# The samples' state update of eight recurrent heads as three products over row groups instead of two

**Profiler page.** One profiled execution on the slowest core, in us unless ns is written; L12 is line 12 of the kernel. 1 busy time (PEld: TensorE's weight loads), 2 busy tenths in 40 slices (PEclk: granted clock), 3 DMA queues, 4 the chain that ended last, 5 costly groups with the idle time before them and its releaser, 6 DMA issues.

```text
span 2822.0 us, 54038 instructions
## 1 busy us (share of the span) xinstructions
PE 2746.6 (97%) x19945; PEld 2704.6 (96%) x19945; DVE 1596.4 (57%) x2637; ACT 1165.8 (41%) x1508; POOL 382.6 (14%) x527
## 2 busy tenths in 40 slices
PE   8999999999999999999999997999999999999997
PEld 7999999899999999999999996999999999999996
DVE  7656665556554455655555557565554555455554
ACT  5544444334333333435554333544433344334432
POOL 1333333221000000060001450110000000000011
PEclk9999999999999999999999999999999999999998
DMA  6444444446545554445544531445555554555543
GB/s 176 125 128 122 129 137 122 124 141 159 141 140 141 146 146 141 132 137 144 140 136 134 144 92 35 126 138 147 147 148 148 149 149 141 144 155 148 145 139 93
DMA packets 739214, 382.97 MB, mean 136 GB/s; under 512 B 13561, under 2 KB 734757, under 8 KB 739141
## 3 DMA queue, kind: packets, MB, share of 16 engines
q1 hardware_dynamic: 722352, 365.34, 45.7%
q10 hardware_dynamic: 14228, 9.31, 1.1%
q0 software_dynamic: 2560, 7.29, 1.0%
HBM read 373.31 MB, written 8.57 MB: 135 GB/s over the span
## 4 chain that ended last, share of the span: by engine, by line
PE 86%; DVE 6%; issue 3%; ACT 3%; POOL 1%; ACTq 1%; DMA 0%; DVEq 0%; SPq 0%; POOLq 0%
PE banks L1540 28%; PE banks L1541 27%; PE banks L1542 27%; ACT wh L484 1%; DVE wl L991 1%; DVE SB L1210 1%; PE banks L1679 1%; PE banks L1687 1%; PE banks L1605 0%; DVE X L1227 0%; DVE CT L1157 0%; PE banks L1685 0%; POOL BX L408 0%; DVE m L1424 0%; DVE m L1422 0%
## 5 line engine op out<-in xcount | busy, mean ns | idle before, releaser
L991 DVE TENSOR_TENSOR wl<-raw,wh 128x1024 fp32r<-128x1024 f32 x708 | 895.2, 1265 | 931.0 <-ACT wh L484 930.3
L1540 PE MATMUL banks<-h,wh 128*128 128x336 f32 (+1 forms) x3648 | 1163.7, 319 | 9.2 <-DVE h L1001 3.6
L1541 PE MATMUL banks<-h,wh 128*128 128x336 f32 (+1 forms) x3648 | 1151.5, 316 | 0.0
L1542 PE MATMUL banks<-h,wl 128*128 128x336 f32 (+1 forms) x3648 | 1149.3, 315 | 0.0
L484 ACT ACTIVATE wh<-raw 128x1024 fp32r<-128x1024 f32 x708 | 748.7, 1058 | 950.0 <-PE banks L1542 936.5
L1540 PEld LDWEIGHTS banks<-h,wh 128*128 128x128 f32 x3648 | 688.8, 189 | 13.9 <-DVE h L1001 4.1
L1541 PEld LDWEIGHTS banks<-h,wh 128*128 128x128 f32 x3648 | 688.2, 189 | 3.3 <-issue 1.7
L1542 PEld LDWEIGHTS banks<-h,wl 128*128 128x128 f32 x3648 | 687.9, 189 | 0.0
L1540 PE MATMUL banks<-act,wh 128*128 128x336 f32 (+1 forms) x1888 | 599.2, 317 | 12.0 <-DVE GA L1091 3.2
L1541 PE MATMUL banks<-act,wh 128*128 128x336 f32 (+1 forms) x1888 | 595.5, 315 | 0.0
L1542 PE MATMUL banks<-act,wl 128*128 128x336 f32 (+1 forms) x1888 | 593.7, 314 | 0.0
(11 more groups left out here) (357 smaller groups left out, 1735.6 us busy)
## 6 DMA issues: line engine op xcount, KB each, us to landing
raw<-in_w_up SPq DMA_DIRECT2D x172, 512.0 KB, 4.0
raw<-in_w_gate SPq DMA_DIRECT2D x172, 512.0 KB, 3.9
raw<-in_w_down SPq DMA_DIRECT2D x160, 448.0 KB, 3.8
raw<-in_w_in_e SPq DMA_DIRECT2D x96, 512.0 KB, 3.8
raw<-in_w_out_e SPq DMA_DIRECT2D x32, 512.0 KB, 4.1
raw<-in_w_down SPq DMA_DIRECT2D x32, 512.0 KB, 4.1
raw<-in_w_in_c SPq DMA_DIRECT2D x16, 512.0 KB, 3.7
raw<-in_w_glu_v SPq DMA_DIRECT2D x16, 512.0 KB, 4.1
```

What stands on the lines that cost most here:

```text
L991: v.tensor_tensor(wl[:, j % RING, :], raw[:, j % RING, :], wh[:, j % RING, :].bitcast(F32), ALU.subtract) \
L1540: pe.matmul(out, whi, hi, start=first and k == 0, stop=False)
L1541: pe.matmul(out, whi, lo, start=False, stop=False)
L1542: ins = pe.matmul(out, wlo, hi, start=False, stop=last and k == kn - 1)
```

**Starting point.**

| what | value |
|---|---|
| median of 3 runs | 2833.07 us |
| the profiled execution | 2823.75 us, its span 2822.0 us |
| TensorE busy | 2746.6 us (97%) |
| VectorE, ScalarE, GpSimd busy | 1596.4, 1165.8, 382.6 us |
| chain that ended last, by engine | PE 86%, DVE 6%, issue 3%, ACT 3% |
| granted clock of TensorE, stretch 500.0 to 506.0 us | 1.00 |
| granted clock of TensorE, stretch 506.0 to 512.4 us | 0.54 |
| `TVM` product on GpSimd, L877, x8 | 1894 ns each |

**Computes.**

```python
# HGRN2 half of the even layer; prompt (16 meta + 256 tokens, chunks of 64) and 8 samples of 8 tokens
def gla_chunk(S0, q, logf, k, v):
    bcum = jnp.cumsum(logf, axis=1)
    diff = bcum[:, :, None] - bcum[:, None, :]
    decay = jnp.where(causal, jnp.exp(jnp.where(causal, diff, 0.0)), 0.0)
    attn = jnp.einsum('bthk,btshk,bshk->bhts', q, decay, k)
    o = jnp.einsum('bhts,bshv->bthv', attn, v) + jnp.einsum('bthk,bhkv->bthv', q * jnp.exp(bcum), S0)
    b_end = bcum[:, -1]
    kd = k * jnp.exp(b_end[:, None] - bcum)
    S = jnp.exp(b_end)[..., None] * S0 + jnp.einsum('bshk,bshv->bhkv', kd, v)   # the state update
    return S, o
...
    o = o * lax.rsqrt(jnp.mean(o * o, axis=-1, keepdims=True) + EPS)            # the attention output's norm
    o = o.reshape(B_, T, D_B) * gn.astype(F32) * jax.nn.silu(g.astype(F32))
...
# trunk, layer 0 of 2
z = h @ w_in_e[i]
xa, ga, q, fz, v, gb = jnp.split(z, EVEN_SPLIT_IDX, axis=-1)
...
out_b, S = hgrn2(q, fz, v, gb, b_S[i], lb_all[i], gn_b[i], is_prompt)
mix = jnp.concatenate([out_a, out_b], axis=-1) @ w_out_e[i]
...
x, fb = conv_ffn(x, f_conv[l], g_ffn[l], w_up[l], w_gate[l], conv_f_w[l], conv_f_b[l], w_down[l])
```

**Patch.** The product of the samples' state update, 80 rows by twice 512 columns, becomes three: rows 0 to 31 (samples 0 and 1) with 256 columns into `BM[0]`, rows 32 to 63 (samples 2 to 5) with 512 columns into `BM[1]`, and rows 64 to 79 (samples 6 and 7) with 256 columns into `BO`. `TVM` and its mask have four places instead of eight. Since `BO` held the attention output, ScalarE reads that output behind tile 0 instead of behind tile 1, and TensorE waits for this reading (`oo`) ahead of the update; with the last head it waits for `oinv`, too, the end of VectorE's reciprocal of the mean squares. The order of `BO`'s users behind it gets a wait for the eight state updates (`s_done`).

```diff
--- before.py
+++ after.py
@@ -213,12 +213,12 @@
             return out
 
         xin, rows = union(at_u, ("xin", [P, 3, D]), ("rows", [P, 9, P]))
-        (XA, CT, IG, AA, HH, GA, Q, FZ, V, GB, SB, K, FM, QF, W, OB, TK, TV, TVM, WR, SS, SR, FE, FT, AT, AX, EM, M8) = union(
+        (XA, CT, IG, AA, HH, GA, Q, FZ, V, GB, SB, K, FM, QF, W, OB, TK, TV, TVM, WR, SS, SR, FE, FT, AT, AX, EM, M4) = union(
             at_u, ("XA", [P, 363]), ("CT", [P, 363]), ("IG", [P, T]), ("AA", [P, T]), ("HH", [P, T]), ("GA", [P, T]),
             ("Q", [P, T]), ("FZ", [P, T]), ("V", [P, T]), ("GB", [P, T]), ("SB", [P, T]), ("K", [P, 3 * P]),
             ("FM", [P, T]), ("QF", [P, T]), ("W", [P, T]), ("OB", [P, T]), ("TK", [P, 3, P]), ("TV", [P, 3, P]),
-            ("TVM", [P, NS, P]), ("WR", [P, 2, P]), ("SS", [P, NS, P]), ("SR", [P, P]), ("FE", [P, NS]),
-            ("FT", [P, 368]), ("AT", [P, T]), ("AX", [P, P + 2 * CH]), ("EM", [P, 339]), ("M8", [P, NS]))
+            ("TVM", [P, NS // 2, P]), ("WR", [P, 2, P]), ("SS", [P, NS, P]), ("SR", [P, P]), ("FE", [P, NS]),
+            ("FT", [P, 368]), ("AT", [P, T]), ("AX", [P, P + 2 * CH]), ("EM", [P, 339]), ("M4", [P, NS // 2]))
         slot_bytes = 2 * T * 4
         sqj, tsq, tss, DG = union(0, ("sqj", [P, 3, 4, D // 4]), ("tsq", [P, 3, 4]), ("tss", [P, 4]), ("DG", [P, 3, P]))
         XC, RT = union(14 * slot_bytes, ("XC", [P, T]), ("RT", [P, T]))
@@ -540,6 +540,8 @@
                     round_tile(ph, i, j)
                     if ended:
                         end_of(i - 1, j)
+                    if ended and j == 0:
+                        output_taken(i - 1)
                     if j == 1:
                         e.wait_ge(evac, ph.group(i, 0) + 1 + BANK_CREDIT)
                         sc.activation(FM[:], FZ[:], ACT.Sigmoid).then_inc(sg, 1)
@@ -566,6 +568,11 @@
                         e.wait_ge(t_in, n)
                         sc.activation(RT[:], RT[:], ACT.Sqrt, scale=-1.0).then_inc(mu, 1)
 
+            def output_taken(i):
+                e.wait_ge(inter, i + 2)
+                sc.activation(OB[:], BO[:, 0:T], ACT.Copy)
+                sc.activation(W[:], BO[:, 0:T], ACT.Square).then_inc(oo, 1)
+
             def end_of(i, j):
 
                 n = i + 1
@@ -576,10 +583,7 @@
                     e.wait_ge(evac, ph.group(i, 5) + 1 + BANK_CREDIT)
                     sc.activation(GA[:], GA[:], ACT.Gelu_apprx_tanh).then_inc(ga, 1)
                 if j == 1:
-                    e.wait_ge(inter, n + 1)
-                    sc.activation(OB[:], BO[:, 0:T], ACT.Copy)
-                    sc.activation(W[:], BO[:, 0:T], ACT.Square).then_inc(oo, 1)
-                    e.wait_ge(u_ready, n)
+                    e.wait_ge(u_ready, i * 3 + 3)
                     e.wait_ge(s_out, i * 32 + 16)
                     sc.activation(SR[:], BA[0][:, 0:P], ACT.Copy).then_inc(sr_copied, 1)
                 if j == 2:
@@ -601,6 +605,8 @@
                 head(i, True)
             first = PH["wout"]
             for t, stages in enumerate(((0, 2), (1, 5), (6,), (), (), (), (), ())):
+                if t == 1:
+                    output_taken(HEADS - 1)
                 for j in stages:
                     end_of(HEADS - 1, j)
                 round_tile(first, t // 4, t % 4)
@@ -874,8 +880,8 @@
                 gp.tensor_tensor(K[:, 0:TP - CH], K[:, 0:TP - CH], decays(CH)[:, PCH - 1:PCH].to_broadcast([P, TP - CH]), ALU.mult)                     .then_inc(ks_end, 1)
                 st.need(ends)
                 e.wait_ge(tv_copied, n)
-                gp.tensor_tensor(TVM[0:80], TV[0:80, 2:3, :].to_broadcast([80, NS, P]),
-                                 M8[0:80].unsqueeze(2).to_broadcast([80, NS, P]), ALU.mult).then_inc(tvm, 1)
+                gp.tensor_tensor(TVM[0:80], TV[0:80, 2:3, :].to_broadcast([80, NS // 2, P]),
+                                 M4[0:80].unsqueeze(2).to_broadcast([80, NS // 2, P]), ALU.mult).then_inc(tvm, 1)
                 e.wait_ge(gates_read, n)
                 st.then(gp.tensor_tensor(IG[:], IG[:], XC[:], ALU.mult))
                 e.wait_ge(mu, n)
@@ -1025,8 +1031,10 @@
                 if w <= 8:
                     n3 = 40 // w if w < 8 else 1
                     v.tensor_copy(EM[:, at + 2 * n:at + 2 * n + n3], EM[:, at:at + n3])
-            v.tensor_reduce(M8[:], ident[:, CH:CH + NS * LS].rearrange("p (m w) -> p m w", w=LS), mybir.AxisListType.X, ALU.add) \
-                .then_inc(masks_made, 1)
+            for r0, u0 in ((0, 0), (32, 2), (64, 4)):
+                own = ident[r0:r0 + 32, CH + u0 * LS:CH + (u0 + 4) * LS].rearrange("p (m w) -> p m w", w=LS)
+                ins = v.tensor_reduce(M4[r0:r0 + 32], own, mybir.AxisListType.X, ALU.add)
+            ins.then_inc(masks_made, 1)
 
             def split_first(j):
                 e.wait_ge(rounded, j + 1)
@@ -1175,11 +1183,12 @@
 
             def chain(i):
 
-                e.wait_ge(u_ready, i + 1)
+                e.wait_ge(u_ready, 3 * i + 3)
                 e.wait_ge(inter, i + 2)
                 for u in range(NS):
+                    kv, at = (BM[0], u) if u < 2 else (BM[1], u - 2) if u < 6 else (BO, u - 6)
                     v.scalar_tensor_tensor(out=SS[:, u, :], in0=SS[:, u, :], scalar=FE[:, u:u + 1],
-                                           in1=BM[u // 4][:, u % 4 * P:(u % 4 + 1) * P], op0=ALU.mult, op1=ALU.add) \
+                                           in1=kv[:, at * P:(at + 1) * P], op0=ALU.mult, op1=ALU.add) \
                         .then_inc(s_done, 1)
 
             def end_of(i, j):
@@ -1681,16 +1690,21 @@
                 if j == 1:
                     e.wait_ge(tk_copied, n)
                     e.wait_ge(tvm, n)
+                    e.wait_ge(oo, n)
+                    if isinstance(i, int):
+                        e.wait_ge(oinv, n)
                     for k, rn in enumerate((P, P, CH)):
                         pe.matmul(BA[0][:, 0:P], TK[0:rn, k, :], TV[0:rn, k, :], start=k == 0, stop=k == 2)
-                    for b in range(2):
-                        ins = pe.matmul(BM[b][:], TK[0:80, 2, :], TVM[0:80, 4 * b:4 * b + 4, :].rearrange("p m v -> p (m v)"),
-                                        start=True, stop=True)
-                    ins.then_inc(u_ready, 1)
+                    for out, r0, rn, m0, mn in ((BM[0], 0, 32, 0, 2), (BM[1], 32, 32, 0, 4), (BO, 64, 16, 2, 2)):
+                        ins = pe.matmul(out[:, 0:mn * P], TK[r0:r0 + rn, 2, :],
+                                        TVM[r0:r0 + rn, m0:m0 + mn, :].rearrange("p m v -> p (m v)"), start=True, stop=True)
+                        ins.then_inc(u_ready, 1)
                 if j == 3:
                     e.wait_ge(sr_copied, n)
                 if j == 5:
                     e.wait_ge(oo, n)
+                    if not isinstance(i, int):
+                        e.wait_ge(s_done, n * NS + NS)
                     pe.matmul(BO[:, 0:T], ones[:], W[:], start=True, stop=True).then_inc(oms, 1)
 
             head(0, False)
```

**After the run.** About level: a run takes 0.46% less time than it did.

The changed kernel took 2813.6 us, the median of 6 runs (2811.39 to 2818.14), and the kernel before 2826.99 us, the median of 6 runs beside it (2825.59 to 2834.26). The ratio is 0.9954, with an interval of 0.9943 to 0.9964. A second series of both, with 12 and 17 runs, gave 2815.58 and 2824.28 us and a ratio of 0.9973 (0.9963 to 0.9983). One later execution of the kernel before, of 3839 us, and one of the kernel with all three products on the same rows, of 11715 us, stand far off and count in no ratio and no mean. So the change makes the kernel faster by 0.3 to 0.5%; the profile after has a span of 2812.4 us against 2822.0.

A forecast was written before the change was run, and what follows sets the result against it. TensorE was taken to set the pace in the heads, its saved time coming off the end. 6.2 us saved over 8 heads less 1.2 us of new waiting gave -5.0 us, so 2828 us, range 2819 to 2836.

The forecast's parts named there:

- the overlap of the three products: Samples' state update in the heads: products on different row groups and banks run side by side, 1.2 us against 1.9.
- The saving in a head: TensorE's state update: 0.7 us less in a head, at best 0.95; 6.2 us taken over 8 heads.
- the order of the records: State update: a product's second record waits for its first, the next product starts beside it: 0.24 + 0.48 + 0.48 us.
- The price of a record: State update: one record of 512 columns holds TensorE for about 0.48 us, the four old ones 1.9 us in a head.
- best case: State update: everything runs beside the 512 columns, saving 0.95 us in a head, 7.6 us over 8 heads.
- The new wait at the last head: End of the last head: TensorE waits once for the reciprocal, from 515.3 to 516.45, adding 1.2 us.
- The 4 us feared beside it: Behind the last head's wait: lower clock adds 4 us, within the 2839 us slow case; slower by over 0.3%: 0.08.
- The parts called free: In the loop ScalarE's earlier reading costs nothing; GpSimd's halved product, 0.95 us less in a head, is off the path.
- The forecast sum: Whole kernel: -6.2 us in the heads + 1.2 us of waiting = -5.0 us.

**Why the prediction was wrong in size.**

**The direction was right, and so was the overlap of the three products.** The forecast was 2828 us, 2819 to 2836, and within 0.3% of the kernel before as the likeliest outcome. The changed kernel took 2813.6 us beside 2827.0, 0.46% faster, and 2815.6 us beside 2824.3 in a second series, 0.27% faster. The reason given was that the three products, on different row groups, run side by side and that TensorE's time in a head comes off the end one for one. The test that decides it gave all three products the same rows, with the same heights, widths and banks: that kernel took 2825.3 us beside 2823.2 us for the kernel before. The use of different row groups is the main cause of the gain: the stretch from the prompt's update to the second product of the next tile fell from 3.23 to 2.17 us in a head, and went back to 3.23 us with the same rows. The Trainium skill, TensorE: Matmul & The Clock Gate, section on why this matters for your kernels, says that products with 32 rows each in row groups of their own run concurrently, and that one of 32 rows by itself takes as long as one of 128. The traces agree: 3.23 us for products of 80 rows and for products of at most 32 rows in one group, 2.17 us in three groups.

**The saving in a head was put too low: 0.7 us forecast, 1.06 us measured.** The step that failed is the order of the records. The prediction let the second record of a product wait for its first and hold up everything behind it, and so came to 0.24 + 0.48 + 0.48 = 1.2 us for the three. The trace shows no such holding up: records of other row groups start while the second record of a first group's product still waits. The product of 512 columns even starts beside the prompt's last product, which has 16 rows and lies in the first group only. The price of a record was wrong too, but the other way: with both old products made twice, the four added records took 1.72 us in a head, 0.43 us each, where 1.9 and 0.48 us were taken. With 0.43 and 0.21 us in its own order the forecast would have saved only 1.72 - 1.07 = 0.65 us, so the order is worth the 0.4 us that are missing. The forecast took 6.2 us for eight heads; the stretch gives 8 x 1.06 = 8.5 us. Even its best case, 0.95 us for a head, was too small, since it had no overlap with the product ahead.

**The new wait at the last head was right.** 1.2 us were forecast and 1.12 us came: TensorE stands until VectorE's reciprocal is through. The 4 us feared beside it, for a stretch at the lower clock behind the wait, did not come: the granted clock is 1.00 in the 6.8 us behind it in the changed kernel. With all three products on the same rows one such stretch did come, with a granted clock of 0.50 from 524.4 to 527.6 us. So the trace's sum is 8.5 - 1.1 = 7.4 us, and the start of the output projection's first addition moved by 7.1 us (531.7 to 524.6). These two traces have the same time at the lower clock ahead of it, 23.9 us; the second trace of the kernel before has 30.7 us, and against its 534.4 us the addition starts 9.8 us earlier. The second series measured 7.6 us (4.8 to 10.4).

**The parts called free were free, as far as the noise lets one see.** With ScalarE's early reading of the attention output as the only change the kernel took 2822.9 us beside 2823.2 us. With GpSimd's mask product at its old width, 1.9 us in a head instead of 1.04, the changed kernel still took 2813.6 us.

**The predicted time was also placed on a high base.** The forecast of 2828 us was 5 us below 2833.07 us, the median of three runs of 2826.5 to 2834.3. With six runs the same kernel has a median of 2827.0 us, and in three later series 2823.2, 2824.3 and 2822.6 us; its profiled execution, 2823.75 us, had stood in the profile all the time. Of the 14 us between 2828 and 2813.6 us, 6 us are this base, 7.4 - 5.0 = 2.4 us the mis-sized saving, and 6 us are what the next paragraph is about. The forecast sum, put on the base of six runs, gives 2822.0 us, which is still above the measured time.

**What stays open.** The first series gave 13.4 us, 6 more than the 7.4 us that the traces explain, and the second 7.6 us by its ratio and 8.7 by its medians. The two ratios, 0.9954 (0.9943 to 0.9964) and 0.9973 (0.9963 to 0.9983), just touch. The 4.7 us between the two differences of medians are spread from series to series of unchanged code: 2.7 us in the kernel before (2827.0 and 2824.3) and 2.0 us in the changed one (2813.6 and 2815.6). Over all series the mean of 62 executions of the kernel before is 2824.1 us, and that of 18 of the changed kernel 2815.7 us. These 8.4 us lie 1 us above the traces' 7.4, so most of the excess of the first series can be put down to such spread. A second effect was looked for in the early reading, in GpSimd's shorter product and in a leverage of TensorE's time in the heads (1.9 us more in each head made 17.2 us, 13.6 to 20.9, where 15 are one for one), and none was shown. What the lower clock adds is argued, not shown. The mean granted clock is 0.9874 over the 18 executions of the changed kernel and 0.9858 over 56 of the kernel before. But the kernel before with the early reading alone has 0.9866 over 12 executions and is no faster. And with GpSimd's mask product at its old width the changed kernel is just as fast, while the stretches at the lower clock add up to 82.9 us in that trace, against 73.4 and 72.9 us in the traces of the changed kernel and 78.4 and 78.3 us in those of the kernel before.

**What to carry to other kernels.**

A product whose contraction is masked into blocks can be cut along its rows: where, as here, the blocks lie in different groups of 32 rows and the results in different banks, each group needs only its own columns, and the groups run at once. Here 2 x 512 columns over 80 rows became 256, 512 and 256, and about the time of the largest remained. Cost such a pack as the longest row group's own queue, count what stands just ahead of it in the queue as well, and look for the bank that it needs: here the freeing of `BO` cost one wait of 1.1 us, at the single place where its reader was late. And take the base of a forecast of half a per cent from the profiled execution and the lowest runs too, not from the median of three alone.

**What the runs showed of the hardware.**

In these traces records of float32 products that lie in different row groups don't start in the order of the program: the 512-column product of rows 32 to 63 was under way at 206.9 us, and the second record of the 16-row product ahead of it started at 207.10 us. The Trainium skill, TensorE: Matmul & The Clock Gate, section on packing small matmuls by row and column tiling, says that matmuls keep the program's order in start and in end; for the starts of these two-record products the trace shows otherwise, and it counts here.

The lower of TensorE's two clock levels, 1.2 GHz, came in single heads of the loop, each time just behind the block of 16 products with 8 columns. In the changed kernel the head of 374 us was one (busy us of each engine, then the granted clock, DMA share and GB/s; the block of small products begins at 374.07 us):

```profile
372.00:375.40 3.40, 3.40 (x32) 3.40 (x30) 1.23 (x1) 2.52 (x4) 1.93 (x3) 1.00 0.65 193
375.80:378.90 3.10, 3.10 (x12) 3.10 (x12) 0.00 (x0) 1.03 (x3) 0.00 (x0) 0.50 0.59 169
```

TensorE is busy all through both stretches, and has done products of full width and then the small ones before the level falls. The period behind such a head is longer, by 1.2 to 1.9 us over the eight traces: in the first trace of before 60.34 us instead of 58.7, in the changed kernel 59.34 instead of 57.8. Which heads are struck changes from one execution to the next of the same kernel (those at 261 and 439 us, then those at 203 and 322 us), and their number was 1 or 2 in six traces and 4 in two: with the three products on the same rows, and with the old products made twice. Why these had more stays open, since the update took 3.23 us with the same rows as in the kernel before. That is one reason why single traces of the same kernel can't be compared to better than a few us. The stretch from the first to the last addition to X, the same code in all, took 2262.7 us in one trace of before and 2258.9 us in the other, with 34.1 and 27.3 us of it at the lower clock.
